# Expert weights split where they landed, with one pool of fourteen landing places

## The diff under test

All fourteen pair places become one pool. At each step (a pair used by TensorE) the places of that pair go back to the pool; first a split due within four pairs takes one for its high part, then landings take what is left, in order. The low part is written over the landed weights, so a pair of a large expert holds two places, its landing and its high part, until TensorE has used it. A landing then waits for the use of the pair that had its place before, and no longer for a low part. The last six pairs of the block keep out of two places that the residual needs, as before. The first ten landings wait for the mixer, four of them now for the last use of the mixer's low parts.

```diff
+PLACES = [("raw", (n + RAW_SLOTS // 4) % (RAW_SLOTS // 2)) for n in range(RAW_SLOTS // 2)] + [
+    (kind, n) for kind in ("hi", "lo") for n in range(W_SLOTS // 2)]
+SPLITS_AHEAD = W_SLOTS // 2
 class Slots:
     def __init__(self):
...
+        for first in range(0, ROUNDS * pairs, pairs):
+            end = first + pairs
+            free, landing, splits = list(PLACES), first, [u for u in range(first, end) if not unsplit(2 * u)]
+            for step in range(first, end):
+                while splits and splits[0] < step + SPLITS_AHEAD and (splits[0] < landing or step == first):
+                    at = next((at for at in free if at[0] == "hi"), None) if step == first else free[0] if free else None
+                    if at is None:
+                        break
+                    u = splits.pop(0)
+                    free.remove(at)
+                    self.hi_at[u], self.hi_prior[u], self.hi_behind[u] = at, prior.get(at), step - 1
+                    prior[at] = u
+                while landing < end:
+                    usable = [at for at in free if landing < end - 6 or at[0] != "raw" or (at[1],) not in H_PAIRS]
+                    if not usable:
+                        break
+                    at = usable[0]
+                    free.remove(at)
+                    self.raw_at[landing], self.raw_prior[landing] = at, prior.get(at)
+                    prior[at] = landing
+                    landing += 1
+                free += [at for at in (self.hi_at.get(step), self.raw_at[step]) if at]
...
+        def hi_of(i, n=1):
+            return granules_at(SLOTS.hi_at[i // 2], True, i, n)
+        def lo_of(i, n=1):
+            return granules_at(SLOTS.raw_at[i // 2], True, i, n)
...
                             prior = SLOTS.raw_prior[i // 2]
-                            if prior is None:
+                            if prior is not None:
+                                sp.wait_ge(e_used, 2 * prior + 2)
+                            elif SLOTS.raw_at[i // 2][0] == "raw":
                                 s = (i + RAW_SLOTS // 2) % RAW_SLOTS
                                 sp.wait_ge(lo_made[s % 6 // 2], MIX[1] + (BLK_MIX, BLK_MIX + 1)[s < RAW_SLOTS // 2] + 1)
-                            elif prior[1]:
-                                sp.wait_ge(e_lo_made, SPLIT_OF[prior[0]] + 1)
                             else:
-                                sp.wait_ge(e_used, 2 * prior[0] + 2)
+                                for j in range(3):
+                                    sp.wait_ge(used[j], MIX[1] + BLK_MIX + 2)
...
-                if SLOTS.split_prior[u] is None:
+                if SLOTS.hi_prior[u] is None:
                     act.wait_ge(used[min(u, 2)], MIX[1] + BLK_MIX + 2)
                 else:
-                    act.wait_ge(e_used, 2 * SLOTS.split_prior[u] + 2)
-                act.activation(split_of(hi_slot, m), raw_of(2 * u, 2), ACT.Copy).then_inc(e_hi_made, 1)
+                    act.wait_ge(e_used, 2 * SLOTS.hi_prior[u] + 2)
+                act.activation(hi_of(2 * u, 2), raw_of(2 * u, 2), ACT.Copy).then_inc(e_hi_made, 1)
...
                 dve.wait_ge(e_hi_made, m + 1)
-                dve.tensor_tensor(split_of(lo_slot, m), raw_of(2 * SPLITS[m], 2), split_of(hi_slot, m).bitcast(F32),
-                                  ALU.subtract).then_inc(e_lo_made, 1)
+                i = 2 * SPLITS[m]
+                dve.tensor_tensor(lo_of(i, 2), raw_of(i, 2), hi_of(i, 2).bitcast(F32), ALU.subtract).then_inc(e_lo_made, 1)
```

## What the kernel has to compute

```python
def swiglu(t, w_gate, w_up, w_down):
    return (jax.nn.silu(t @ w_gate) * (t @ w_up)) @ w_down

def moe_swiglu(x, w_router, w_gate, w_up, w_down):   # w_gate[e], w_up[e]: 1024 x 1792; w_down[e]: 1792 x 1024, float32
    logits = (t @ w_router).astype(jnp.float32)
    top_vals, top_idx = lax.top_k(logits, TOP_K)     # 2 of 8
    top_w = jax.nn.softmax(top_vals, axis=-1)
    gates = jnp.sum(jax.nn.one_hot(top_idx, N_EXPERTS) * top_w[..., None], axis=1)
    for e in range(N_EXPERTS):
        out = out + gates[:, e:e + 1] * swiglu(t, w_gate[e], w_up[e], w_down[e])
```

## Where the time went without the edit

| | |
|---|---|
| time, median of 3 runs | 1120.54 us (1118.87 to 1123.61) |
| the profiled execution's own time | 1122.59 us, its span 1120.7 us |
| PE busy | 1100.4 us (98%) |
| DVE busy / ACT busy | 639.2 us (57%) / 527.9 us (47%) |
| subtraction of a pair's low part (L1647), `w_lo` | x54, 2112 ns mean |
| copy to a pair's high part (L1105), `w_hi` | x54, 1774 ns mean |
| DMA | 294.95 MB, mean 263 GB/s over the span |

### One profiled run, no edit

One profiled execution on the slowest core, in us unless ns is written; L12 is line 12 of the kernel. 1 busy time (PEld: TensorE's weight loads), 2 busy tenths in 40 slices (PEclk: granted clock), 3 DMA queues, 4 the chain that ended last, 5 costly groups with the idle time before them and its releaser, 6 DMA issues.

```text
span 1120.7 us, 15472 instructions
## 1 busy us (share of the span) xinstructions
PE 1100.4 (98%) x5523; PEld 826.2 (74%) x5523; DVE 639.2 (57%) x921; ACT 527.9 (47%) x713; POOL 39.5 (4%) x84
## 2 busy tenths in 40 slices
PE   9999999999999999999999999999989999999996
PEld 8888877888888888888877888844359843458842
DVE  6568877765455456468877689901138710148602
ACT  6545767454344345555757457610037510146412
POOL 3002000000000001002001000000000000000000
PEclk9999999999999999999999999999999999999998
DMA  9765533677655354655535649999999999999994
GB/s 325 272 162 176 182 113 124 196 254 272 191 184 186 116 190 135 219 134 188 178 105 172 195 146 332 387 395 418 417 418 411 340 405 419 417 418 416 320 415 184
DMA packets 135496, 294.95 MB, mean 263 GB/s; under 512 B 25486, under 2 KB 50156, under 8 KB 134908
## 3 DMA queue, kind: packets, MB, share of 16 engines
q1 hardware_dynamic: 134016, 288.23, 71.4%
q0 software_dynamic: 960, 5.28, 1.3%
q10 hardware_dynamic: 444, 0.47, 0.1%
HBM read 292.90 MB, written 1.05 MB: 262 GB/s over the span
## 4 chain that ended last, share of the span: by engine, by line
PE 79%; DMA 17%; DVE 2%; issue 1%; ACT 0%; SPq 0%; ACTq 0%; DVEq 0%
PE bank L1879 22%; PE bank L1881 22%; PE bank L1880 22%; DMA w_hi_raw<-in_moe_w_down 5%; DMA raw<-in_moe_w_gate 5%; DMA w_hi_more_raw<-in_moe_w_up 2%; DMA raw<-in_moe_w_down 2%; PE bank L2339 2%; PE bank L2131 2%; DMA w_hi_raw<-in_moe_w_up 2%; PE bank L1925 1%; PE bank L2368 1%; PE bank L2111 1%; PE bank L2119 1%; PE bank L2297 1%; DVE w_lo L1647 1%
## 5 line engine op out<-in xcount | busy, mean ns | idle before, releaser
L1291 DVE TENSOR_TENSOR w_lo<-raw,w_hi 128x1024 fp32r<-128x1024 f32 (+4 forms) x141 | 238.0, 1693 | 135.2 <-ACT w_hi L856 134.4
L856 ACT ACTIVATE w_hi<-raw 128x1024 fp32r<-128x1024 f32 (+5 forms) x141 | 201.5, 1431 | 144.1 <-PE bank L1881 144.1
L1879 PE MATMUL bank<-w_hi,aT_hi 128*128 128x512 f32 (+1 forms) x592 | 238.6, 403 | 0.3
L1881 PE MATMUL bank<-w_hi,aT_lo 128*128 128x512 f32 (+1 forms) x592 | 230.1, 389 | 0.0
L1880 PE MATMUL bank<-w_lo,aT_hi 128*128 128x512 f32 (+1 forms) x592 | 229.7, 388 | 0.0
L1647 DVE TENSOR_TENSOR w_lo<-raw,w_hi 128x1792 fp32r<-128x1792 f32 (+1 forms) x54 | 113.8, 2112 | 48.4 <-ACT w_hi L1105 47.7
L1881 PEld LDWEIGHTS bank<-w_hi,aT_lo 128*128 128x128 f32 x592 | 111.1, 188 | 22.5
L1879 PEld LDWEIGHTS bank<-w_hi,aT_hi 128*128 128x128 f32 x592 | 111.3, 188 | 22.1 <-issue 0.8
L1880 PEld LDWEIGHTS bank<-w_lo,aT_hi 128*128 128x128 f32 x592 | 111.4, 188 | 21.0
L1105 ACT ACTIVATE w_hi<-raw 128x1792 fp32r<-128x1792 f32 (+1 forms) x54 | 95.8, 1774 | 54.8 <-DMA raw<-in_moe_w_gate 26.3
L2339 PE MATMUL bank<-raw,x_small 128*64 128x448 f32 x320 | 64.2, 544 | 0.0
(11 more groups left out here) (339 smaller groups left out, 1631.0 us busy)
## 6 DMA issues: line engine op xcount, KB each, us to landing
raw<-in_moe_w_gate SPq DMA_DIRECT2D x96, 448.0 KB, 5.8
raw<-in_moe_w_up SPq DMA_DIRECT2D x80, 448.0 KB, 10.7
raw<-in_moe_w_down SPq DMA_DIRECT2D x62, 512.0 KB, 6.3
raw<-in_w_in SPq DMA_DIRECT2D x40, 768.0 KB, 4.4
raw<-in_dense_w_gate SPq DMA_DIRECT2D x22, 512.0 KB, 3.9
raw<-in_dense_w_up SPq DMA_DIRECT2D x22, 512.0 KB, 4.6
raw<-in_dense_w_down SPq DMA_DIRECT2D x11, 1024.0 KB, 5.0
raw<-in_w_in SPq DMA_DIRECT2D x20, 512.0 KB, 4.9
```

The lines of the kernel that those rows point to most:

```text
L856: act.activation(dst, src, ACT.Copy).then_inc(hi_made[j], 1)
L1291: dve.tensor_tensor(dst, src, high, ALU.subtract).then_inc(lo_made[j], 1)
L1879: pe.matmul(dst, x_hi, b_hi, start=start, stop=False)
L1881: return pe.matmul(dst, x_lo, b_hi, start=False, stop=stop)
```

## Expected

The weights' stream was taken to bound the mixture-of-experts layer, except while a large expert is multiplied. Four slices' losses of 2.4, 1.9, 1.9 and 2.4 us made 8.6, taken as 8: 1112.5 us, 8 times in 10 between 1106 and 1118.

## Measured

Run time went down by 0.57%.

The changed kernel takes 1114.78 us (median of 4 runs, 1114.44 to 1115.2) against 1121.07 us for the kernel before beside it: ratio 0.9943, 95% interval 0.9922 to 0.9965, some 6.3 us faster.

A forecast was written before the change was run, and what follows sets the result against it.

The forecast's parts named there:

- That depth stays the same and a lag goes: At the landing places: pairs ahead stay the same in count; a lag of about 4 us, one ScalarE and one VectorE pass, goes.
- the stall behind the router's VectorE work: In the loader's waits for the VectorE subtraction, 103.3 us in 54 waits, one of 16.7 us; the stall was to go.
- That the empty slice before the first large expert is worth little: Slice at 52 GB/s before the first large expert: of 8.8 us lost, little regained, as ten pairs were nearly full.
- That TensorE waits in the stretches of small experts: In stretches of small experts the queue runs at its full 419 GB/s and TensorE waits for the weights.
- The sum: Four ten-microsecond slices around large experts lost 2.4, 1.9, 1.9 and 2.4 us against 419 GB/s, together 8.6 us.
- a discount: From 8.6 to 8 us: some pacing by TensorE remains, though neighbouring slices lost a little too.
- That transfers gained behind the third large expert's start buy nothing: Behind its first split, 993.77 us, the chain names TensorE and no transfer until the last outputs; that stretch only moves earlier.
- The way to slower: Within large experts TensorE waits for late splits, some 2 us each, giving 1128 us; slower by over 0.5%: chance 0.08.

## Review

### Why the prediction was right, and where its reason was not

The forecast was 1112.5 us, 8.0 us faster, within 1106 to 1118; measured are 1114.78 us, 6.3 us faster.

**The cause.** A landing place is released when TensorE has used the pair, no longer when VectorE has made the low part of a later pair. So the stream of weights runs further ahead while a large expert is multiplied, and the first pair of the next large expert, two small experts later, lands in time: 4.55 us earlier at the second, 8.67 us at the third. TensorE's waits for the first low part there, 2.22 and 1.91 us, are gone. With the wait for the low part put back in the changed kernel, pool and in-place low parts kept, both waits came back and it took 1121.75 us, ratio to the kernel before 1.0001 (0.9989 to 1.0014). So the other two parts of the change gain nothing by themselves that these runs could show; they make the release possible.

**That depth stays the same and a lag goes: right.** The prediction said that the count of pairs ahead does not grow, and that the lag of one ScalarE and one VectorE pass goes, with the stall behind the router's VectorE work. The run just named bears it out: fourteen pooled places with the old lag are worth as much as the old tables. The lag has about the size that was forecast, 4 us: with the old wait the first high part of the second large expert starts 3.63 us later than without it (828.57 against 824.94 us), and one pass of ScalarE and one of VectorE take 1.70 and 2.02 us.

**That the empty slice before the first large expert is worth little: right.** The prediction gave little for the ten microseconds from 660 us on, since the places were nearly full before TensorE began. The change raised that slice from 52 to 369 GB/s, which looks in the trace like the largest single gain. With the old release for the first ten landings alone the slice moved 103 GB/s and the kernel took 1114.05 us, ratio 0.9934 (0.9919 to 0.9948): the places filled later, while TensorE worked on the first large expert, so the reason was a little off. The other way round, with the early landings kept and the old release for all others, it took 1122.24 us, ratio 1.0004 (0.9992 to 1.0017).

**That TensorE waits in the stretches of small experts: wrong.** This is the step that failed. The prediction took the full queue there (419 GB/s) for the bound and priced each lost byte at its full time. Yet the slice of the kernel before from 920 to 930 us, from which it took that rate, has TensorE busy for 10.00 of its 10 us. The chain of waits of the kernel before does name transfers from 734 to 829 us, but at 804.5 us both kernels start the same product within 0.05 us, so TensorE had lost nothing to the queue by then. It lost only at the end: 0.7 us in the last products of the small expert before, 2.22 us at the second large expert and 1.91 us at the third. From the first product of the second large expert to that of the third the changed kernel's TensorE works 160.65 us (830.24 to 990.89), with no wait but two of 0.73 us inside small experts, which the profile puts down to no other engine and which the kernel before has too. Three experts are 66.06 MB (3 x 3 x 1024 x 1792 x 4 bytes), at 418 GB/s 158.0 us. The two were within 2% of each other, so a queue that lost a few microseconds more than these 2.6 came out behind, by no more than a few. Halving the small experts' transfers in the kernel before gave 1114.94 us against 1120.92 us beside it: relief from late transfers was worth 6 us in all. The same halving in the changed kernel gave 1114.61 us, no gain, though it saves an estimated 26 us of the queue per small expert (half of 22.02 MB at 418 GB/s). The floor of both is TensorE's own work.

**The sum: near by luck for the transfers, and too large for the time.** The prediction added what four slices of ten microseconds, two in the first large expert and two at the end of the second, lost against 419 GB/s: 8.6 us, 8 after a discount. At the third large expert the weights were in fact 8.67 us earlier, but the agreement is luck. In the changed kernel the slices at the same four times moved 344, 327, 380 and 395 GB/s (before 320, 340, 338 and 318), by the same sum 3.1 us regained and not 8.6. Of the 8.67 us TensorE could use 6.79; its first product there no longer waits, and the first low part is ready 2.0 us before it is needed (986.83 + 2.03 = 988.86, product at 990.89). In the profiled runs the gain is made of 3.15 us up to the second large expert (2.22 of waiting, 0.7 in the small expert's last products, which waited for their weights), 3.64 us up to the third (1.91 of waiting, 1.4 of slow matmuls, below) and 1.0 us behind it, 7.8 us in all; over all runs the medians lie 6.3 us apart. That the time came out within the range in spite of the failed step is in part luck: pricing each lost byte at its full time comes near only because TensorE's work and the queue's were within 2% of each other.

**That transfers gained behind the third large expert's start buy nothing: right.** From there to the end the kernel before took 123.0 us and the changed one 122.0 us, each in one execution; no run shows the cause of the 1.0 us.

**The way to slower did not come.** The prediction's case for 1128 us was that the in-place subtraction or the new order of places makes splits late inside large experts. The in-place subtraction takes what it took into another place (means of 2.02 to 2.03 us for a gate or up pair in both kernels), and TensorE does not wait inside a large expert.

### What to carry to other kernels

A landing place that a helper engine frees comes free late by the helper's passes (here 1.70 us on ScalarE and 2.02 us on VectorE) and by whatever else stands in the helper's queue (here one wait of 16.7 us before the first large expert; with such a wait of 12.8 us kept there the changed kernel lost nothing, 1114.05 us). If the helper can write over its input, the place can be freed by the last reader instead, at the same count of places. A queue at full rate and a chain of waits that runs through transfers do not say what their relief is worth: here the chain gave transfers 17% of the span, and relieving them gave 6 us. Compare each engine's own work over the same stretch, since the gain ends where the next one is the bound. To find that floor, let the loads of a stretch shrink and keep the work: here halving the small experts' loads left the changed kernel at 1114.61 us, so it had reached its floor for faster loads of small experts.

### What the runs showed of the hardware

In the kernel before, after the wait of 2.22 us at the second large expert, nine matmuls of 448 columns took 3.38 us (833.39 to 836.77), where the same nine take 1.94 us in the changed kernel (830.24 to 832.18): 1.4 us beside the wait itself. The granted clock of that slice is 0.83 on average, and 0.56 from 834 to 837 us, so part of it is at the lower level of 1.2 GHz:

```profile
830.00:840.00 10.00, 7.78 (x36) 6.92 (x35) 8.46 (x5) 8.53 (x6) 0.00 (x0) 0.83 1.03 418
```

The wait of 1.91 us at the third large expert, and waits of 1.92, 2.14 and 2.16 us at such starts in the runs with the old release put back, were followed by matmuls at the full rate; one of 2.23 us was followed by slow ones. The Trainium skill, in "TensorE: Matmul & The Clock Gate", section "Wait — 56ns, not 53.3ns?", gives the spacing of matmuls as the columns over 1.2 GHz when the array is cold, an estimate of 373 ns for 448; the trace agrees with 0.37 us. For the warm array that section gives the columns over 2.4 GHz and some 2.5 ns, an estimate of 189 ns; these matmuls, each with weights of its own, ran at 203 to 207 ns, and the measurement decides.

A wait of two microseconds thus costs a varying amount. Runs of the kernel before spread from 1118.6 to 1123.87 us, those of the changed kernel from 1114.44 to 1115.2. That the clock makes the spread is likely but not shown. The profiled runs with slow matmuls at the second large expert had spans of 1120.7 and 1120.2 us, and one with two such waits and full rate 1118.1 us. Of the 29 runs of the kernel before beside the experiments, the 13 with a granted clock of 0.994 or 0.995 over the whole run took 1121.0 to 1123.87 us, the 9 with 0.997 or 0.998 took 1118.6 to 1121.1 us. But with the old release put back for all landings but the first ten, runs at 0.997 took up to 1123.6 us, so the clock is not all of it.
